# Reordering the opening loads of a two-layer trunk kernel: the conditions' vector first, q's decay table and the identity later

## What was changed

The load of `vecBT` (norm gains, conditions, convolution weights; 40 KB) moves ahead of the four loads of x. The loads of `qrow` (256 KB, rows of 2 KB per partition) and of `ident` (64 KB, rows of 512 B) move behind the wait for the second half of the shift's weights, ahead of the other tokens. VectorE gets one more wait, for the identity, ahead of its copy in bf16.

```diff
     def sp_program(sp):
+        sp.dma_start(out=vecBT[:, :], in_=vecB[:, :]).then_inc(*ld["vB"].up(0, by=16))
         for k in range(0, 8, 2):
             sp.dma_start(out=xT[:, k:k + 2, :], in_=xin[:, k:k + 2, :]).then_inc(*ld[f"x{k}"].up(0, by=16))
-        sp.dma_start(out=vecBT[:, :], in_=vecB[:, :]).then_inc(*ld["vB"].up(0, by=16))
         sp.dma_start(out=vecAT[:, :], in_=vecA[:, :]).then_inc(*ld["vA"].up(0, by=16))
         sp.dma_start(out=rdeT[:, :], in_=rde[:, :]).then_inc(*ld["rde"].up(0, by=16))
         sp.dma_start(out=colsT[:, :], in_=cols[:, :]).then_inc(*ld["cols"].up(0, by=16))
         sp.dma_start(out=triT[:, :], in_=tri_d[:, :]).then_inc(*ld["tri"].up(0, by=16))
+        sp.wait_ge(*piece_ready(("mod", 0, 0, 1)))
         sp.dma_start(out=qrow[:, :, :], in_=qrow_d[:, :, :]).then_inc(*ld["qrow"].up(0, by=16))
         sp.dma_start(out=ident[:, :], in_=ident_d[:, :]).then_inc(*ld["ident"].up(0, by=16))
-        sp.wait_ge(*piece_ready(("mod", 0, 0, 1)))
         for b in range(3):
             sp.dma_start(out=xo[:, b, :, :], in_=xoth[b]).then_inc(*ld[f"xo{b}"].up(0, by=16))
...
         def resid(n, l, which, key, table, sh_l, sh_which):
             if n == 1:
+                dve.wait_ge(*ld["ident"].at(0))
                 dve.tensor_copy(identb[:, :], ident[:, :]).then_inc(*ve.up("identb"))
```

## The program it belongs to

```python
def trunk(x, cond, ret_states, layers, final_norm, rows):
    for i in range(DEPTH):
        p = layers[i]
        sh1, sc1, g1, sh2, sc2, g2 = adaln(cond, p["w_mod"], p["b_mod"])   # silu(cond) @ w_mod + b_mod
        hmod = rms_norm(x, p["norm1"]) * (1.0 + sc1) + sh1
        if i % 2 == 0:
            mix, s_new = even_mixer(hmod, ...)      # retention and gMLP
        else:
            mix = odd_mixer(hmod, ...)              # gated short convolution
        x = x + g1 * mix
        hmod = rms_norm(x, p["norm2"]) * (1.0 + sc2) + sh2
        x = x + g2 * channel_mlp(hmod, p["ffn_w1"], p["ffn_w2"])
    return rms_norm(x, final_norm)

# in the retention, per chunk:
    q_decay = jnp.exp((pos + 1.0) * log_gamma[:, None])[:, :, None]
    cross = jnp.einsum("bhid,bhde->bhie", qi, s) * q_decay
```

## Where the time went without the edit

| what | us |
|---|---|
| median of 3 runs | 690.19 |
| profiled execution, device time | 689.33 |
| its span (slowest core) | 688.3 |
| TensorE busy | 644.3 (94%) |
| VectorE busy | 366.5 (53%) |
| ScalarE busy | 300.4 (44%) |
| first x load issued, landed after | 1.06, 5.0 |
| vector vecB issued, landed after | 3.11, 12.4 |
| qrow issued, landed after | 6.47, 10.6 |
| identity issued, landed after | 7.13, 10.2 |
| cached state (1 MB) issued, landed after | 60.10, 36.1 |
| gMLP bias (256 KB) issued, landed after | 60.47, 42.9 |

### Profiler output for the unedited kernel

One profiled execution on the slowest core, in us unless ns is written; L12 is line 12 of the kernel. 1 busy time (PEld: TensorE's weight loads), 2 busy tenths in 40 slices (PEclk: granted clock), 3 DMA queues, 4 the chain that ended last, 5 costly groups with the idle time before them and its releaser, 6 DMA issues.

```text
span 688.3 us, 12477 instructions; the slowest of 8 cores (685.0 to 688.3 us)
## 1 busy us (share of the span) xinstructions
PE 644.3 (94%) x4367; PEld 383.7 (56%) x4367; DVE 366.5 (53%) x816; ACT 300.4 (44%) x515; POOL 44.4 (6%) x87
## 2 busy tenths in 40 slices
PE   0699999879899999999999999999999999999995
PEld 0245645436566655665665656666665656444584
DVE  0273545564384546766998215665557666411234
ACT  0745745437443468777221213111268777510111
POOL 1000000100000000000100000010000000000000
PEclk9889999999999999999999999999999999999998
DMA  8999997742689999697799999899784668550013
GB/s 227 147 167 203 221 202 118 105 94 79 117 138 159 171 165 171 113 158 129 109 159 171 172 169 170 151 168 169 111 149 87 122 93 153 93 92 1 1 47 137
DMA packets 17931, 93.03 MB, mean 135 GB/s; under 512 B 2384, under 2 KB 5840, under 8 KB 8144
## 3 DMA queue, kind: packets, MB, share of 16 engines
q0 software_dynamic: 11088, 78.78, 69.6%
q1 hardware_dynamic: 6784, 13.48, 6.1%
HBM read 165.78 MB, written 5.24 MB: 248 GB/s over the span
## 4 chain that ended last, share of the span: by engine, by line
PE 90%; ACT 3%; DVE 2%; issue 2%; DMA 2%; SPq 0%; DVEq 0%; ACTq 0%
PE ps L678 53%; PE ps L357 17%; PE ps L881 12%; PE ps L414 2%; DMA vecBT<-vecB 2%; PE ps L437 1%; PE ps L375 1%; PE ps L433 1%; ACT sqo L995 1%; PE ps L374 0%; ACT nsq L917 0%; DVE xT L1583 0%; DVE bst L1372 0%; PE ps L551 0%; PE ps L807 0%
## 5 line engine op out<-in xcount | busy, mean ns | idle before, releaser
L678 PE MATMUL ps<-hT,ring 128*128 128x512 bf16 (+1 forms) x1408 | 232.8, 326 | 0.3 <-DVE wbias L1530 0.3
L678 PEld LDWEIGHTS ps<-hT,ring 128*128 128x128 bf16 x1408 | 137.4, 98 | 88.8 <-issue 0.5
L1532 DVE TENSOR_TENSOR tq<-ps,rstd 128x256 f32<-128x256 f32 (+1 forms) x160 | 87.8, 555 | 66.9 <-ACT aT L1166 34.0
L1163 ACT ACTIVATE rl<-tq,wbias 128x256 f32<-128x256 f32 (+1 forms) x128 | 76.3, 606 | 27.1 <-DVE tq L1532 25.9
L881 PE MATMUL ps<-aT,ring 128*128 128x512 bf16 (+1 forms) x512 | 83.8, 326 | 1.1 <-DVE tq L1532 1.1
L678 PE MATMUL ps<-aT,ring 128*128 128x512 bf16 (+1 forms) x512 | 84.2, 326 | 0.0
L1233 DVE SCALAR_TENSOR_TENSOR prod<-ring,scB 128x1024 bf16<-128x1024 bf16 x64 | 76.1, 1218 | 0.0
L881 PEld LDWEIGHTS ps<-aT,ring 128*128 128x128 bf16 x512 | 50.0, 98 | 34.9 <-issue 1.6
L1151 ACT ACTIVATE hT<-xT,Amod 128x256 bf16<-128x256 f32 (+1 forms) x48 | 26.8, 605 | 95.2 <-DVE xT L1495 95.2
L678 PEld LDWEIGHTS ps<-aT,ring 128*128 128x128 bf16 x512 | 49.9, 98 | 32.3
L1166 ACT ACTIVATE aT<-rl 128x768 bf16<-128x768 f32 x64 | 54.0, 843 | 5.9
(11 more groups left out here) (143 smaller groups left out, 660.3 us busy)
## 6 DMA issues: line engine op xcount, KB each, us to landing
ring<-l_ffn_w POOLq DMA_DIRECT2D x32, 1024.0 KB, 15.6
ring<-l_w_mod POOLq DMA_DIRECT2D x24, 1024.0 KB, 16.8
ring<-l_w_in POOLq DMA_DIRECT2D x14, 1024.0 KB, 21.1
xT<-xin SPq DMA_DIRECT2D x4, 768.0 KB, 10.5
xo<-xoth SPq DMA_DIRECT2D x3, 1024.0 KB, 25.1
ring<-l_w_out POOLq DMA_DIRECT2D x4, 768.0 KB, 12.8
ns<-Sfp SPq DMA_DIRECT2D x8, 256.0 KB, 2.3
ring<-l_w_out POOLq DMA_DIRECT2D x2, 1024.0 KB, 14.0
```

The costliest lines, as they stand in the source:

```text
L678: inst = pe.matmul(PS[b][:, 0:width], w[:, k, m * 128:(m + 1) * 128], rhs(k), start=(first and k == ks[0]), stop=(last and k == ks[-1]))
L1163: act.activation(rl[:, m % 2, a:b_], tq[m % 3][:, a:b_], AF.Relu, bias=wbias[2 * l][:, m, c:c + 1]).then_inc(*ac.up("relu", l, m, gi))
L1532: dve.tensor_tensor(out[:, a:b_], PS[b][:, 0:b_ - a], rstd[:, a:b_], OP.mult).then_inc(*ve.up(*sig, gi))
```

## On the chip

Run time went up by 1.7%.

| | before | after |
|---|---|---|
| median | 689.83 us | 700.84 us |
| profiled execution | 689.33 us | 701.27 us |
| span of its slowest core | 688.3 us (core 5) | 700.0 us (core 0) |
| TensorE busy | 644.3 us | 643.3 us |

The ratio is 1.0167, 95% interval 1.0147 to 1.0187: 11 to 11.5 us slower, which is inside the 2% band. TensorE's busy time is the same to 1 us, so most of the loss is waiting. One of the four runs before, 718.96 us, fell in a slower state of the chip: it counts in the median of 689.83 us and not in the ratio.

A forecast was written before the change was run, and what follows sets the result against it. TensorE, busy for 94% of the span, was taken as the bound, so a shift of the opening stays to the end. 690.2 + 10 of waiting - 0.7 of gain made 699.5 us, range 689 to 705.

The forecast's parts named there:

- two delays: Before the k product, q's decay exponentials start 5 us late; the other tokens' second-block squares 10 us late, containing the 5.
- How long the table takes: q's table, issued at 52.28 us behind a busy weight queue, was to land near 62 us.
- 2 us of latency: Part of the landing time of q's table, beside 8 us of turns.
- 8 turns of 1.0 us: q's table has 128 packets, 8 per engine, each taking 1.0 us beside the weight queue: 8 us.
- packets count and not bytes: In the hardware queue, 2 KB packets cost full turns; if served by bytes, tables take under 3 us, kernel 689.3 us.
- the other tokens' delay: Loads behind both tables come about 14 us later; second block near 91 us holds up the squares of 80.51 by 10.
- A little lost clock: In TensorE's idle stretches, perhaps a little clock lost on top of the net 699.5 us; no size given.
- The gain: At the opening, 320 KB less ahead of the weights saves about 1.1 us, less 0.4 for the vector's issue: about 0.7.

## Looking back

### Why the prediction was right, and which of its steps were off

**The main cause.** The change makes the kernel 11 to 11.5 us slower (689.83 to 700.84 us by the medians, ratio 1.0167) because q's decay table, issued behind the weights of the second shift half at 52.9 us, lands only 12.9 us later beside the busy weight queue. ScalarE makes q's decays from this table ahead of the copies of q, and TensorE can start the k products only behind these copies. With the table issued at the start, ScalarE began the exponentials at 56.74 us; now it begins at 65.93. TensorE stands idle 9.51 us for the copies of q (0.79 before), and the k products behind run at the lower clock, 10.52 us in place of 7.96. 9.2 + 2.6 makes 11.8 us on the slowest core, and the squares of the other tokens' second block start 11.8 us late. Moving the two tables alone, with the vector left behind x, costs the same: ratio 1.0160. With q's table back at its place the wait for the copies of q is 0.8 us again, and the ratio 1.0075.

**Direction and size: right, but by the wrong one of two delays.** 699.5 us was forecast for a measured 700.84 us. The cause was the forecast one: small loads, slow because of packets and not of bytes, pass the moments at which they are needed. But the forecast had two delays, 5 us at the copies of q and 10 us at the other tokens' second block, with the second the larger and its 10 us as the loss. On the slowest core it was the first that counted, with 11.8 us. That the number still came out near is in part luck, because the two turned out nearly equal: the second block landed 11.3 us behind the old start of its squares (91.8 against 80.51). By an estimate from these two times, a table landing in time, with the other tokens as late as they were, would have cost about 11 us all the same. No run sent the other tokens ahead of the tables, so the two delays were not measured apart.

**How long the table takes: mis-sized.** The forecast took 2 us of latency and 8 turns of 1.0 us, 10 us in all, and had ScalarE start 5 us late. It was 12.9 us and 9.2 us late (the table was also issued 0.6 us later than the other tokens before). The turns were sized well: between 57 and 64 us 122 packets of the hardware queue moved, about 0.9 us for each of an engine's. The latency was not: no packet of that queue moved before 56 us, and only one before 57, so some 4 us passed between the issue and the turns, and 1 to 2 us more between the last turn and the landing. No row stood behind the 2 us; the load measured that comes nearest to it, the vector issued in the changed kernel before any other load, landed after 2.3 us on engines that were still idle.

**That packets count and not bytes: right.** The identity alone behind the wait, 64 KB in 128 packets, took 12.4 us to land, against 12.9 for the table's 256 KB in 128. The table in two loads, the same 256 KB in 256 packets, took until 18.6 us after the first issue, and the kernel 707.1 us in its one run. The Trainium skill's page "DMA: Bandwidth & Descriptors" (section "Queues, rings and completion order") says that each of the 16 engines goes round between the queues that have work, a packet at a time, and that a packet there holds about 9 to 17 descriptors. The runs agree in kind: from 57 to 64 us 122 packets of the hardware queue, with 0.24 MB, went for 133 of the weight queue, with 0.97 MB. They do not show one turn for several rows: the table's 8 rows of each engine were spread over those 7 us. The first line is the hardware queue from 56 to 57 us, the others are both queues from 57 to 64:

```profile
q1 hardware_dynamic: 1, 0.00, 0.6%
...
q0 software_dynamic: 133, 0.97, 82.3%
q1 hardware_dynamic: 122, 0.24, 14.3%
```

This is the kernel after, core 0: queue, packets, MB, share of 16 engines. Nearly one packet of the small loads went for each of the weights, with a quarter of the bytes.

**That the other tokens' delay makes the loss 10 us: not on the slowest core.** The forecast had the second block land 14 us later, near 91, and hold up its squares by 10 us (its own 78 and 14 make 92). It landed near 91.8 us, 14 us later as forecast, but its squares had by then moved to 92.28 us because of the first wait and the slow clock. The two delays overlap and the larger one counts. The second is real where the first one is taken away: with q's table early and only the identity late, the squares of the second block waited 2.75 us for their data and the kernel lost 5.2 us (ratio 1.0075).

**The clock: named, not sized.** "A little lost clock" was 2.6 us, a fifth of the loss. In the idle stretch the granted clock went from 1.00 to 0.50 and stayed low for 5 us of work. The Trainium skill's page "TensorE: Matmul & The Clock Gate" (section "What's actually happening") says that idleness throttles the array and activity releases it, and the trace agrees. With the wait filled by 38 matmuls the clock stayed at 1.00 and the k products took 7.96 us again; the kernel's time, ratio 1.0154 (1.0113 to 1.0195), is too close to the changed kernel's to show what that was worth.

**The gain: not there.** 0.7 us was expected from 320 KB less ahead of the weights. The squares do begin far earlier (9.24 against 17.07 us), but the modulation waits for its weights, and the weights came no sooner: the first was issued at 14.96 us against 14.12, the second shift half was in at 52.91 against 52.28 on the slowest core (51.7 against 51.2 in the mean of the eight). With the vector alone ahead of x the ratio was 1.0006 (0.9994 to 1.0017). That part of the change is neutral: an earlier start of the squares is worth nothing there, as forecast, because TensorE then waits for the weights. The 0.7 us was to come from the tables' 320 KB, and it did not show.

**Left open.** With both tables issued one piece of weights earlier, near 33 us, nobody waits for them and most of the loss is gone, but the ratio is 1.0037 (1.0020 to 1.0054) and not 1. On its slowest core the k products start 2.3 us late: the q products ahead of them started 1.1 us late, behind later weights, and took 1.7 us longer at a lower clock. Whether the tables' packets slow the weight stream a little or something else is late was not settled.

### What to carry to other kernels

Before moving a small load behind a big stream, count its packets per DMA engine and the loads behind it in the same queue, not its bytes: here 64 KB and 256 KB in 128 packets both took over 12 us, and 6 to 7 us more for each further 128 packets. Compare that landing with the deadline of its first reader, and take the larger of overlapping delays, not their sum. An engine that starts earlier gains nothing while the next one waits for a stream whose start did not move, and a wait of TensorE can cost more than its length, by the slow clock behind it (here 9.5 us of idleness and 2.6 us more).

### What the runs showed of the hardware

- The same load of 128 packets landed 10.6 us after issue behind x, and 12.0 to 13.2 us after issue beside the weight queue (tables alone late, over the eight cores), while a 40 KB load, issued at 1.06 us ahead of all others, landed after 2.3 us.
- Beside the weight queue no packet of the table moved in the first 3 us after its issue at 52.9 us, and one before 57 us; then they moved at 17 a microsecond over 16 engines, and the load had landed at 65.8 us.
- Loads of one queue in sequence landed 5.9 to 7.3 us apart for 128 packets of 512 B or 1 KB (all runs with such loads behind each other, all cores), and 9.5 to 9.8 us apart for 128 packets of 8 KB (the other tokens' blocks of the changed kernel, landing near 82.0, 91.8 and 101.3 us): sixteen times the bytes of the 512 B packets for half as much time again.
- TensorE was idle from 61 to 70.3 us in the changed kernel. The granted clock was 1.00 in the stretch 61 to 64 us, 0.72 from 64 to 67 and 0.50 from 67 to 70; with matmuls again from 70.3 us it was 0.57 from 73 to 76 and 1.00 from 76.
